# The fourth channel group of a 31-tap depthwise convolution on GpSimd instead of VectorE, and half of the projection's PSUM copies on VectorE instead of ScalarE

**Trace summary.** How to read it: one execution, slowest core, us unless ns; L and a number is a source line. 1 busy time by engine, 2 the same in 40 slices (tenths; PEclk the granted TensorE clock), 3 DMA queues, 4 the chain that set the end, 5 groups by cost and what they waited for, 6 DMA issues and landing times.

```text
span 2741.6 us, 36668 instructions
## 1 busy us (share of the span) xinstructions
PE 2566.6 (94%) x15741; PEld 2489.4 (91%) x15741; DVE 1383.8 (50%) x2002; ACT 743.0 (27%) x1220; POOL 267.1 (10%) x251
## 2 busy tenths in 40 slices
PE   5999788869999999999999799899999999999995
PEld 5999667649999999999999799899999999999994
DVE  2699876565733333333335743557433333333356
ACT  3111266563511111111113521234111111111133
POOL 2210032212200000000001300022000000000022
PEclk7999899989999999999999899999999999999998
DMA  7211220154211111111113321232211111111131
GB/s 215 49 34 46 82 80 9 46 170 128 62 47 47 47 47 47 42 37 47 47 44 96 106 77 31 59 118 62 62 36 42 47 47 47 47 43 35 47 93 66
DMA packets 217921, 173.37 MB, mean 63 GB/s; under 512 B 9121, under 2 KB 195601, under 8 KB 217752
## 3 DMA queue, kind: packets, MB, share of 16 engines
q1 hardware_dynamic: 211488, 159.41, 19.6%
q0 software_dynamic: 4960, 11.49, 1.4%
q10 hardware_dynamic: 1320, 0.24, 0.1%
HBM read 152.45 MB, written 18.93 MB: 63 GB/s over the span
## 4 chain that ended last, share of the span: by engine, by line
PE 81%; DVE 12%; ACT 3%; issue 2%; DMA 1%; POOL 1%; SPq 0%; DVEq 0%; ACTq 0%; POOLq 0%
PE PS L641 25%; PE PS L642 25%; PE PS L643 25%; DVE CACC L1490 5%; PE PS L813 2%; DVE ST L1555 1%; DVE WLO L1406 1%; ACT PB L1111 1%; DMA RAW<-in_w_in_even 1%; DVE RSD L1679 1%; PE PS L655 1%; PE PS L776 1%; PE PS L793 1%; PE PS L656 1%; PE PS L780 0%
## 5 line engine op out<-in xcount | busy, mean ns | idle before, releaser
L641 PE MATMUL PS<-AH,WHI 128*128 128x368 f32 x3360 | 1122.0, 334 | 32.8 <-DVE WLO L1406 13.3
L642 PE MATMUL PS<-AL,WHI 128*128 128x368 f32 x3360 | 1117.0, 332 | 0.0
L643 PE MATMUL PS<-AH,WLO 128*128 128x368 f32 x3360 | 1112.8, 331 | 0.0
L641 PEld LDWEIGHTS PS<-AH,WHI 128*128 128x128 f32 x3360 | 637.4, 190 | 37.8 <-DVE WLO L1406 14.4
L642 PEld LDWEIGHTS PS<-AL,WHI 128*128 128x128 f32 x3360 | 636.3, 189 | 2.6 <-issue 0.6
L643 PEld LDWEIGHTS PS<-AH,WLO 128*128 128x128 f32 x3360 | 636.4, 189 | 0.0
L1744 DVE TENSOR_TENSOR HF<-S,PS 128x368 f32<-128x368 f32 x132 | 71.0, 538 | 678.3 <-ACT S L1046 678.3
L641 PE MATMUL PS<-HH,WHI 128*128 128x368 f32 x1056 | 353.5, 335 | 24.6 <-issue 16.7
L1031 ACT CAST WHI<-RAW 128x1024 fp32r<-128x1024 f32 x224 | 224.1, 1050 | 537.7 <-PE PS L643 530.4
L642 PE MATMUL PS<-HL,WHI 128*128 128x368 f32 x1056 | 352.8, 334 | 0.0
L643 PE MATMUL PS<-HH,WLO 128*128 128x368 f32 x1056 | 352.3, 334 | 0.0
(11 more groups left out here) (261 smaller groups left out, 1815.1 us busy)
## 6 DMA issues: line engine op xcount, KB each, us to landing
RAW<-in_w_ffn_gate SPq DMA_DIRECT2D x52, 512.0 KB, 3.9
RAW<-in_w_ffn_up SPq DMA_DIRECT2D x52, 512.0 KB, 4.9
RAW<-in_w_ffn_down SPq DMA_DIRECT2D x52, 512.0 KB, 3.6
RAW<-in_w_in_even SPq DMA_DIRECT2D x20, 512.0 KB, 5.0
Y<-x_spill SPq DMA_DIRECT2D x12, 736.0 KB, 8.7
RAW<-in_w_out_even SPq DMA_DIRECT2D x16, 512.0 KB, 4.9
RAW<-in_w_in_odd SPq DMA_DIRECT2D x16, 512.0 KB, 4.0
RAW<-in_w_out_odd SPq DMA_DIRECT2D x16, 512.0 KB, 4.6
```

The costliest lines, as they stand in the source:

```text
L641: pe.matmul(out, wh, xh, start=first, stop=False)
L642: pe.matmul(out, wh, xl, start=False, stop=False)
L643: return pe.matmul(out, wl, xh, start=False, stop=last)
```

**Old kernel.**

| what | value |
|---|---|
| time, median of 3 runs | 2740.99 us (2740.6 to 2743.24) |
| time of the profiled execution | 2743.24 us |
| span of the profiled execution | 2741.6 us |
| TensorE busy | 2566.6 us, 94% |
| VectorE busy | 1383.8 us, 50% |
| ScalarE busy | 743.0 us, 27% |
| GpSimd busy | 267.1 us, 10% |
| from 200 to 225 us: TensorE | busy 25.00 us, 151 products |
| from 200 to 225 us: VectorE | busy 24.30 us |
| from 200 to 225 us: ScalarE | busy 4.90 us |
| from 200 to 225 us: GpSimd | busy 0.00 us |

**Computes.**

```python
def depthwise_causal(x_ext, w):
    c = x_ext.shape[-1]
    return lax.conv_general_dilated(x_ext, w[:, None, :].astype(x_ext.dtype), window_strides=(1,),
                                    padding='VALID', dimension_numbers=('NWC', 'WIO', 'NWC'),
                                    feature_group_count=c)

def even_projections(x, w_in, b_f):
    h = x @ w_in
    u, g, q, k, v, f = jnp.split(h, cuts, axis=-1)
    a = u * jax.nn.sigmoid(g)
    ...
    logf = jax.nn.log_sigmoid((f + b_f).astype(jnp.float32)).astype(x.dtype)
    return a, q, k, v, logf

def conformer_tail(a_ext, w_dw, b_dw, g, b):
    y = depthwise_causal(a_ext, w_dw) + b_dw
    return jax.nn.silu(layer_norm(y, g, b))
```

**Change tried.** VectorE's convolution covers three of the four channel groups. The fourth (k = 3) is computed by GpSimd, after it has sent off the convolution's state rows: two halves of 520 prompt columns, the second with the sample columns beside it, and for each tap a multiply into a temporary tile and an add to the accumulator, every operation waiting for the one before. Its tiles are those of S and HF, which are free at that time. VectorE deals out 3 taps behind each unit of stages 1 to 3 (3, 3 and 4 before) and 4 behind each unit of stages 4 to 9 (15 in a row for a stage before). In stages 4 to 9 the second bank of each unit is copied to QKV by VectorE, after ScalarE's copy of the first, instead of by ScalarE.

```diff
-TAPS = 5
+TAPS = 4
...
+            k, acc, tmp, steps = HT - 1, HF[:].rearrange("p b n -> p (b n)"), S[:].rearrange("p b n -> p (b n)"), [0]
+
+            def pool_op(ins):
+
+                steps[0] += 1
+                ins.then_inc(pool_step, 1)
+                gp.wait_ge(pool_step, steps[0])
+
+            for lo, hi in ((0, TP // 2), (TP // 2, TP)):
+                m = hi - lo
+                pieces = [(acc[:, 0:m], tmp[:, 0:m], lambda j: prompt_cols(AEXT, HA, k, lo, hi, HA - j))]
+                if hi == TP:
+                    pieces.append((by_seq(acc[:, m:m + NS * NQ]), by_seq(tmp[:, m:m + NS * NQ]), lambda j: sample_cols(AEXT, HA, k, HA - j)))
+                for j in range(CW):
+                    for out, part, src in pieces:
+                        if j == 0:
+                            pool_op(gp.tensor_scalar(out, src(j), row(k, R_DW), row(k, R_BDW), ALU.mult, ALU.add))
+                        else:
+                            pool_op(gp.tensor_scalar(part, src(j), row(k, R_DW + j), 1.0, ALU.mult, ALU.mult))
+                            pool_op(gp.tensor_tensor(out, out, part, ALU.add))
+                n = m + (NS * NQ if hi == TP else 0)
+                pool_op(gp.tensor_copy(AEXT[:, k, lo:lo + n], acc[:, 0:n]))
             gp.wait_ge(kb_sent, 96)
             gp.wait_ge(lfd_sent, 16)
             for i in range(4):
                 gp.wait_ge(stg_sent[i], 16 * STG_ALL[i])
             gp.sem_inc(ab_open, 1)
             gp.dma_start(SELC[:].rearrange("p s q -> p (s q)"), t["consts"][:, K_SEL:K_ALL]).then_inc(sel_in, 16)
-            gp.wait_ge(conv_done, HT)
+            gp.wait_ge(conv_done, HT - 1)
...
-                    if it == 2 and j == 1:
-                        act.wait_ge(sta_sent, 16 * (1 + NS))
                     for c in range(NC):
                         gated(GU_QKV + 6 * it + 3 * j + c, (3 * j + c) % 2, ACT.Copy, S, QKV[:, 4 * it + 2 * j, chunk(c)])
-                        act.copy(QKV[:, 4 * it + 2 * j + 1, chunk(c)], PS[:, 2 * ((3 * j + c) % 2) + 1, 0:C]).then_inc(gu_free, 1)
...
-                for k in range(HT):
+                for k in range(HT - 1):
...
-                    for _ in range(3 + c // 2):
+                    for _ in range(3):
                         next(conv)
...
-                for _ in range(3 * TAPS):
-                    next(conv, None)
+                else:
+                    dve.wait_ge(sta_sent, 16 * (1 + NS))
+                for c in range(NC):
+                    n = 3 * q + c
+                    dve.wait_ge(s_ready, GU_QKV + n + 1)
+                    dve.tensor_copy(QKV[:, 2 * q + 1, chunk(c)], PS[:, 2 * (n % 2) + 1, 0:C]).then_inc(gu_free, 1)
+                    for _ in range(TAPS):
+                        next(conv, None)
```

**Effect.** The edit cost 1.7% of the run time.

The kernel after the change took 2788.8 us (median of 4 runs, 2785.05 to 2789.95) against 2740.8 us before on the same chip: ratio 1.0173, 95% interval 1.0157 to 1.0188. It is 48 us slower.

The account below looks back on a forecast made before the run. The prediction took TensorE and VectorE as both full. VectorE, losing about 85 us beside GpSimd's adds, would delay the forget product from 309 to 360 to 370 us, adding 50 to 60 us: 2798 us, range 2764 to 2838.

Parts of the forecast that it names:

- the path: Forget product ends near 360 to 370 us rather than 309, putting 50 to 60 us on the path; GpSimd ends about 350 to 370.
- no gain to be had: Where the change acts, TensorE hardly waits, so relieving VectorE of 31 taps (47 us) brings little back: 2 to 3 us.
- the 2 to 3 us named as a gain: VectorE's tail behind the forget product, the only time expected back from moving the taps: 2 to 3 us.
- that the engines would collide: GpSimd's adds and VectorE's taps slow each other; the opposite, hardly any disturbance, would give 2738 us; faster 0.07, same 0.07.
- let the adds pay: GpSimd's adds in the fourth channel group, some 91 us, become about 130 beside VectorE's taps.
- The row behind the prediction: Earlier trace: GpSimd add beside VectorE subtractions took 2.64 instead of 1.78 us, the pair of subtractions 4.89 instead of 2.34.
- the 350 to 370 that were named: GpSimd's convolution of the fourth channel group ends about 350 to 370 us; unhindered it would end near 318.
- VectorE's loss: VectorE keeps a third of its pace beside GpSimd's adds, loses about 85 us on 123 us of work, ends near 360.
- 50 to 60 were named: Delay on the path through the late forget product, 50 to 60 us, and more if the multiplies collide as well.
- the sum (57 us): The whole slowdown in the forecast of 2798 us, from 50 to 60 us added on the path; slower 0.86.

**Why the prediction was right on the time and wrong on the path.**

**The cause.** A tap on VectorE (one step of the convolution: multiply the input by one weight and add it to the accumulator) reads two tensors in SBUF, the input and the accumulator, and GpSimd's multiplies and adds for the fourth channel group read SBUF too. Beside each other both slow down: a tap over the prompt columns went from 1.30 to 1.88 us, a wide multiply on GpSimd mostly from 0.70 to 1.57. Attention, which GpSimd opens when its convolution is done and keys and values are stored, opened at 387.58 us instead of 339.37, and this delay of 48.2 us is the whole loss. With the taps' second operand taken from PSUM, and the number and width of all instructions kept (the taps then do not accumulate), the kernel took 2735.2 us instead of 2788.8; with GpSimd's convolution left out it took 2739.2, against 2740 for the kernel before. So the 48 us come from this collision.

**Right: no gain to be had.** The prediction read from TensorE's 151 products in 25 us that it was full in these stages, and that VectorE's 25.3 us a stage stood beside it without holding it much. (A stage of 144 products at that pace is 23.8 us, not 23.9.) With the fourth channel group computed by nobody the time was 0.9997 of before (interval 0.9987 to 1.0007), and VectorE waited 24.8 us for units of TensorE. Of the 2 to 3 us named as a gain, for VectorE's last work behind the projection, 1.4 us showed in that run's trace (attention opened at 337.98 us for 339.37), and the interval of the times, about 2.7 us to either side, neither shows nor excludes them.

**Right: that the engines would collide.** It was taken from one place in the trace before, where a GpSimd add met two subtractions of VectorE with both inputs in SBUF (4.89 us for the pair instead of 2.34), and carried over to the taps, because they also read two such operands. The run with one operand in PSUM shows that this was the right feature to look at. The Trainium skill, in "SBUF — State Buffer", section "Who interferes with whom", says that a VectorE instruction with two SBUF inputs contends with a GpSimd instruction that reads SBUF, and that one with at most one such input does not, outside certain fast modes. For the taps the traces agree on both sides: 1875 ns with two inputs, 1295 with one. But VectorE's copy back into AEXT, with one input, took 1.88 us instead of 0.73 beside GpSimd in that same run; whether it ran in one of those modes, no run here shows. The section "SBUF: two separate sides" of the same page says that whoever starts first gets the shared ports for the whole instruction and that the other fully blocks. The 0.87 us that a multiply mostly waits, whatever its size (1.57 for 0.70, 1.19 for 0.32), speaks for waiting rather than a slower pace. But GpSimd's round of one multiply and one add took 3.05 us from 163.21 to 166.26, beside taps of 2.95 us each, and a multiply, an add and a tap with its sample part take 0.70 + 1.31 + 1.58 = 3.59 us alone: some half microsecond did overlap.

**Missed: who pays.** The prediction let the adds pay (91 us becoming 130) and kept the multiplies at their price, with "more" if they collided as well. It was the reverse: the 60 wide adds averaged 1.41 us for 1.31, the 60 wide multiplies 1.39 for 0.70, the 30 narrow ones 0.95 for 0.32. All adds together took 96 us, all multiplies 112 where their undisturbed prices give 52. The row behind the prediction was of an add beside subtractions of weights, and beside those an add did pay in this kernel too (2.26 us); beside taps it was the multiply. Why it falls to the multiply there is open. GpSimd's chain went from 176 us (with VectorE's taps left out) to 231 us, and ended at 386.9 us, beyond the 350 to 370 that were named.

**Mis-sized: VectorE's loss.** Named was about 85 us, from a third of its pace beside each add. Measured: a tap with its sample part went from 1.58 to 2.51 us, which over 66 taps is 61 us, and VectorE in all was busy 69 us longer than in the same kernel without GpSimd's convolution (1414.1 us for 1345.3). The forget product ended at 351.8 us, 43 us later than before, where 50 to 60 were named.

**Failed: the path.** The prediction let the forget product set the time, and GpSimd end before it mattered. In fact attention opened 0.7 us behind GpSimd's last copy, at 387.6 us, while the last store of keys and values, which the late projection had pushed back, was issued at 378.6 us and landed 2.6 us later. With the copies back on ScalarE the forget product ended 20 us sooner, and the time fell only from 2788.8 to 2785.3 us. The two delays, 43 us through the projection and 48 us through GpSimd, lay close together; a loss on VectorE sized too high stood in for GpSimd's chain sized too low, and so the sum (57 us) came near the measured 48. That nearness is luck: the collision was foreseen, the path by which it reached the time was not.

**What to carry to other kernels.**

Before moving work from VectorE to GpSimd, count the SBUF operands of what VectorE runs meanwhile: here a two-operand tap went from 1.30 to 1.88 us beside GpSimd, while the same tap with one operand in PSUM stayed at 1.30. The count is not all of it: a copy with one SBUF operand went from 0.73 to 1.88 us there. Ask first whether VectorE sets the pace at all: an engine busy 24.3 of 25 us beside a TensorE busy 25.00 had nothing to give back. And look at what the helper releases when it is done: GpSimd had an idle stretch of 181 us, but it also opened the next stage; a chain of 185 dependent small operations fitted in while it took 176 us, with VectorE's taps left out, and made that stage late when it took 231.

**What the hardware showed that was not expected.**

The same collision had already been in the kernel before, in small: four GpSimd copies of 64 columns, which TensorE's transposes wait for, took 2.80 us beside two-operand taps there, 0.77 us with the taps reading PSUM, and 0.76 us with the taps left out. First the kernel before, then the run with one SBUF operand:

```profile
146.11 2.80 POOL L526 COPY ACMP<-AEXT 128x64 f32<-128x64 f32 x4 [39.94 <-DVE AEXT L1438]
```

```profile
143.71 0.77 POOL L526 COPY ACMP<-AEXT 128x64 f32<-128x64 f32 x4 [39.16 <-DVE AEXT L1457]
```

From 125 to 175 us TensorE's granted clock averaged 0.95 and 0.91 of the full 2.4 GHz in the kernel before and 1.00 in that run, the forget product ended at 302.0 instead of 308.9 us, and attention opened at 332.23 instead of 339.37. This may be the 0.2% by which the run beats the kernel before; no run separates the two. What keeps the clock up there is open: with the copies back on ScalarE it was 1.00 from 125 to 175 us too, and there the four small copies took 2.80 us again.

Where TensorE waited, its granted clock was lower too. After the change it did 94 products in 19.54 busy us from 225 to 250 us, at a granted clock of 0.84; at 151 products in 25.00 us, with the clock at 1.00 before the change, it would have done 118 in that busy time. An estimate from the same rows: from 175 to 350 us its 791 products took 146.2 busy us, and at 25.00 us for 151 they would take 131. So some 15 of the 43 us by which the forget product came late go with the lower clock, and about 29 are the waits for VectorE's copies.
